# Chunks of 32 tokens instead of 64 in a chunked delta-rule recurrence

### What does this kernel compute?

```python
def rwkv7_mixer(zr, zk, zv, zw, za, zg, w0, w2, a0, a2, g2, k_k, k_a, r_k, ln_w, ln_b):
    ...
    def step(state, inp):
        r_t, w_t, k_t, v_t, kk_t, a_t = inp
        sa = jnp.einsum('bhij,bhj->bhi', state, -kk_t)
        state = (state * w_t[:, :, None, :] + sa[..., None] * (kk_t * a_t)[:, :, None, :]
                 + v_t[..., None] * k_t[:, :, None, :])
        return state, jnp.einsum('bhij,bhj->bhi', state, r_t)

    s0 = jnp.zeros((B, H, N, N), f32)
    _, y = lax.scan(step, s0, (tm(r_h), tm(w_h), tm(k_h), tm(v_h), tm(kk), tm(a_h)))
    y = tm(y)
    mu = jnp.mean(y, axis=-1, keepdims=True)
    var = jnp.mean(jnp.square(y - mu), axis=-1, keepdims=True)
    y = ((y - mu) * lax.rsqrt(var + RWKV_GN_EPS)).reshape(B, S, C) * ln_w + ln_b
    bonus = jnp.sum(r_h * k_h * r_k, axis=-1, keepdims=True) * v_h
    out = (y + bonus.reshape(B, S, C)) * g
```

### Which lines change?

The chunk is 32 tokens instead of 64. The inversion and the running sums have five levels instead of six; the loop that carries the state has four steps per tile instead of two. The masks for pairs of the same chunk follow, and the table of masks is one smaller. In the second tile `finish(0)` still stands behind level 4 (the fifth), which is now the last. The tile stays at 128 tokens.

```diff
-CH = 64
+CH = 32
 NCH = N // CH
-CPT = P // CH
-LEVELS = 6
...
-NCST2 = 2 * P + LEVELS * P + 2 * 16
+NCST2 = 2 * P + 5 * P + 2 * 16
...
-        self.cmask = at(B_CST2 + (2 + LEVELS) * P, 2, 16)
+        self.cmask = at(B_CST2 + 7 * P, 2, 16)
...
-    LEVELS = LEVELS
+    LEVELS = 5
...
             keys_values(0)
-            for c in range(CPT):
-                n = CPT * t + c
+            for c in range(4):
+                n = 4 * t + c
                 rows_ = slice(c * CH, (c + 1) * CH)
                 pe.wait_ge(s["s_kept"].sem, s["s_kept"].at(n + 1))
...
-                if c < CPT - 1:
+                if c < 3:
                     keys_values(c + 1)
...
-        first = (LEVELS + 1) % 2
-        link(v.tensor_scalar(self.c[first], self.c[0], -math.exp(-0.5), None, ALU.mult))
-        for n in range(LEVELS):
-            of, to, d = c[(first + n) % 2], c[(first + n + 1) % 2], 1 << n
+        link(v.tensor_scalar(self.c[0], self.c[0], -math.exp(-0.5), None, ALU.mult))
+        for n in range(5):
+            of, to, d = c[n % 2], c[1 - n % 2], 1 << n
             v.tensor_copy(to[:, :, 0:d], of[:, :, 0:d])
             last = v.tensor_tensor(to[:, :, d:CH], of[:, :, d:CH], of[:, :, 0:CH - d], ALU.add)
-            if n < LEVELS - 1:
+            if n < 4:
                 link(last)
...
-            for c_ in range(CPT):
-                n = CPT * t + c_
+            for c_ in range(4):
+                n = 4 * t + c_
...
-    for n in (1 << i for i in range(LEVELS)):
+    for n in (1, 2, 4, 8, 16):
         parts.append((s // (2 * n) == t // (2 * n)) & (s % (2 * n) < n) & (t % (2 * n) >= n))
```

More of the change, by code:

```diff
@@ L40 @@
 HEADS = 8
-CH = 64
+CH = 32
 NCH = N // CH
-CPT = P // CH
-LEVELS = 6
-assert 1 << LEVELS == CH
 CMP_LEN, CMP_STRIDE = 32, 16
```

### What did one profiled run look like?

One profiled execution on the slowest core, in us unless ns is written; L12 is line 12 of the kernel. 1 busy time (PEld: TensorE's weight loads), 2 busy tenths in 40 slices (PEclk: granted clock), 3 DMA queues, 4 the chain that ended last, 5 costly groups with the idle time before them and its releaser, 6 DMA issues.

```text
span 4818.0 us, 71986 instructions
## 1 busy us (share of the span) xinstructions
PE 4517.5 (94%) x29706; PEld 4061.2 (84%) x29706; DVE 1583.0 (33%) x2975; ACT 1736.9 (36%) x2736; POOL 2710.6 (56%) x1314
## 2 busy tenths in 40 slices
PE   8999999999989899898889999999998889999998
PEld 5777777778778799886788999999876788999998
DVE  2211222032013421344568311114434568211114
ACT  3223322232133243443233444444443233444443
POOL 2343243444444277651176888887751266888886
PEclk9999999999999999988899999999988899999999
DMA  6623365222223144440043355555440032355554
GB/s 252 238 103 95 93 243 208 88 88 97 95 105 106 51 162 172 155 173 1 18 149 110 123 183 183 183 183 188 175 153 1 35 144 98 140 183 183 183 183 153
DMA packets 100147, 659.35 MB, mean 137 GB/s; under 512 B 10464, under 2 KB 16864, under 8 KB 22368
## 3 DMA queue, kind: packets, MB, share of 16 engines
q1 hardware_dynamic: 90000, 638.46, 36.6%
q10 hardware_dynamic: 9936, 17.86, 1.4%
HBM read 646.84 MB, written 9.44 MB: 136 GB/s over the span
## 4 chain that ended last, share of the span: by engine, by line
PE 86%; DVE 8%; ACT 2%; POOL 2%; issue 1%; DMA 1%; SPq 0%; ACTq 0%; DVEq 0%; POOLq 0%
PE ps L250 23%; PE ps L251 23%; PE ps L252 23%; PE ps L2595 3%; PE ps L2391 3%; POOL ring_rest L266 1%; PE ps L405 1%; PE ps L1448 1%; PE ps L1479 1%; DVE arena L2115 1%; PE ps L1801 1%; PE ps L1011 1%; DMA arena<-in_mod_weights 1%; DVE arena L2797 1%; DVE arena L2062 1%
## 5 line engine op out<-in xcount | busy, mean ns | idle before, releaser
L266 POOL TENSOR_TENSOR ring_rest<-ring,rounded 128x1024 fp32r<-128x1024 f32 x992 | 2416.4, 2459 | 1549.1 <-ACT rounded L238 1296.3
L250 PE MATMUL ps<-part,rounded 128*128 128x256 f32 (+1 forms) x5760 | 1841.5, 320 | 100.6 <-POOL ring_rest L266 30.1
L251 PE MATMUL ps<-part,rounded 128*128 128x256 f32 (+1 forms) x5760 | 1828.2, 317 | 0.0
L252 PE MATMUL ps<-part,ring_rest 128*128 128x256 f32 (+1 forms) x5760 | 1826.7, 317 | 0.0
L250 PEld LDWEIGHTS ps<-part,rounded 128*128 128x128 f32 x5760 | 1111.2, 193 | 207.2 <-issue 33.5
L252 PEld LDWEIGHTS ps<-part,ring_rest 128*128 128x128 f32 x5760 | 1110.7, 193 | 69.1
L251 PEld LDWEIGHTS ps<-part,rounded 128*128 128x128 f32 x5760 | 1111.6, 193 | 66.8
L238 ACT ACTIVATE rounded<-ring 128x1024 fp32r<-128x1024 f32 x528 | 528.7, 1050 | 738.1 <-PE ps L252 728.4
L2752 ACT ACTIVATE rounded<-ring 128x1024 fp32r<-128x1024 f32 x464 | 489.0, 1054 | 321.3 <-DMA ring<-in_weights 316.8
L250 PE MATMUL ps<-x_parts,rounded 128*128 128x256 f32 x1984 | 565.1, 285 | 4.8 <-DVE x_parts L583 3.4
L251 PE MATMUL ps<-x_parts,rounded 128*128 128x256 f32 x1984 | 563.6, 284 | 0.0
(11 more groups left out here) (341 smaller groups left out, 4561.7 us busy)
## 6 DMA issues: line engine op xcount, KB each, us to landing
ring<-in_weights SPq DMA_DIRECT2D x528, 1024.0 KB, 4.8
arena<-in_mod_weights SPq DMA_DIRECT2D x72, 1024.0 KB, 7.8
held<-arena ACTq DMA_DIRECT2D x20, 256.0 KB, 5.5
arena<-held SPq DMA_DIRECT2D x20, 256.0 KB, 4.1
arena<-bias_scratch ACTq DMA_DIRECT2D x2, 2048.0 KB, 9.8
bias_scratch<-arena ACTq DMA_DIRECT2D x1, 3072.0 KB, 32.1
x<-in_x SPq DMA_DIRECT2D x1, 2048.0 KB, 10.0
arena<-in_keys ACTq DMA_DIRECT2D x2, 1024.0 KB, 4.7
```

The source lines that it names most:

```text
L250: mm(out, w[0], a[0], start=start, stop=False)
L251: mm(out, w[0], a[1], start=False, stop=False)
L252: return mm(out, w[1], a[0], start=False, stop=stop)
L266: eng.tensor_tensor(c.ring_rest[:, slot, half], c.ring[:, slot, half], c.rounded[:, (self.s0 + r) % ROUNDED, half].bitcast(F32), ALU.subtr ...
```

### How long did it take before?

| | |
|---|---|
| time, median of 3 runs | 4815.97 us (4807.04 to 4819.8) |
| the profiled execution | 4819.8 us, span 4818.0 us |
| mean granted TensorE clock | 0.955 |
| TensorE matmul / weight load busy | 94% / 84% |
| VectorE / ScalarE / GpSimd busy | 33% / 36% / 56% |
| TensorE share of the chain that ended last | 86% |
| granted clock in 2274 to 2280 us, then 2280 to 2289 us | 1.00, then 0.50 |

### Faster or slower?

Run time went up by 0.52%.

The kernel with chunks of 32 tokens takes 4838.19 us (median of 4 runs, 4836.96 to 4841.16) against 4813.57 us before (4 runs, 4807.04 to 4819.8). The ratio is 1.0052, with a 95% interval of 1.0035 to 1.0069: slower by 24.6 us.

A forecast was written before the change was run, and what follows sets the result against it. Bound taken: a serial dependency chain between TensorE, ScalarE and VectorE in each second-network layer, unhidden by weight streams. Credits of 36.8 us against 53.5 us added gave +16.7 us, cut by the clock to about +6: 4822 us, 80% range 4804 to 4838.

The forecast's parts named there:

- 37 us of credit: Serial chain of both layers: inversion levels 25.2 us, normalization moved into VectorE's idle 9.6 us, prefix sums 2 us; together 36.8 us.
- The levels: Triangular inversion: one level of 6.3 us removed in each of four token tiles, 25.2 us, plus 9.6 us from the normalization.
- The running sums: Prefix sums in each layer: they lose a step of about 1 us per layer, 2 us in all.
- The price of a step: State loop: two recurrence steps added per tile, eight in all, at 6.69 us each despite fewer rows, 53.5 us.
- The clock giving back 10 to 12 us: Longer loop leaving clock 0.50 before its end, and faster products after the inversion: 5 to 6 us gained for each.
- The strongest way out on the fast side: State loop: full clock for about half the added steps, some 4.5 us each; additions cost 40 us, time about 4800 us.
- The slow side that was named: State loop stays at half clock, with VectorE's small updates stretched by GpSimd's work: 4835 us.

### Why was the prediction wrong?

The forecast was 4822 us, 6 us slower than the 4816 us known then and within 0.3% of it, from 37 us of credit, 53.5 us of cost and some 11 us given back by TensorE's clock. Measured were 24.6 us more (4838.19 us against 4813.57 us), to the slow side and just past the upper end of the range.

**The main cause.** The change trades four serial levels of the inversion for eight serial steps of the state loop, and a step costs as much with 32 tokens as with 64: 6.64 us against 6.69 us. The four loops (two tiles of 128 tokens in each of two layers) with their output products became 55.5 us longer, and the stretches up to the last subtraction 34.7 us shorter. With the 2.6 us that the running sums gave, that is 18.2 us of loss; another 5.7 us came from stretches in which TensorE has the same work in both kernels. The two largest of these, the attention products ahead of the stage and the stage's tail, show another granted clock than before. Each side was run alone. With four steps and all six levels the kernel took 4873.68 us, 60.7 us more than before; with five levels and two steps 4782.74 us, 30.3 us less. What halving the chunk saves is one short level per tile; what it adds is two rounds of TensorE and VectorE waiting for each other.

**The levels: right.** The forecast was 25.2 us for four levels at 6.3 us each and 9.6 us for the first tile's normalization, which would move into an idle of VectorE, 34.8 us together. The traces show 13.3 us in the first tiles and 21.4 us in the second, 34.7 us. VectorE's idle ahead of the loop in the second tile shrank to 0.56 us.

**The running sums: right, with a consequence that was missed.** They were forecast to lose a step of about 1 us per layer, and gave 1.3 us. But between them and the stage lie attention products of another mixer, which the change leaves alone. VectorE's earlier end let TensorE start them after a wait of 6.2 us instead of 7.5 us, and in the first layer the clock stayed low longer (0.51 in 2172 to 2194 us, where the kernel before had 0.98 in 2177 to 2195 us): a group of eight products took 3.78 us instead of 1.99 us, and the attention stretch 87.98 us instead of 78.81 us. In the second layer the same shift saved 2.5 us. The sum is +6.7 us in the traces, more than a quarter of the loss. With a redundant step that made VectorE's preparation, of which the sums are a part, 23.8 us long again instead of 22.5 us, the stretches went back to 78.81 and 80.67 us.

**The price of a step: right for the steps, short by the products behind them.** Eight steps at 6.69 us, 53.5 us, were forecast. The steps alone grew by 52.1 us and the output products behind them by 3.4 us. In second tiles these took 2.1 us longer each: before, the granted clock was 0.90 over the last 4 us of them, after the change 0.69 (first layer).

**The clock giving back 10 to 12 us: wrong, and this is the step that failed.** Two terms were assumed. First, a longer loop would leave the half clock before its end (5 to 6 us). It did not: the granted clock was 0.50 (1.2 GHz; 1.00 is 2.4 GHz) through all four steps of all four loops and rose only in the output products behind the loop, as it did with two steps. A step therefore kept the price that it has at half clock, 6.64 us in the first tiles. The low level did not end after a time, as assumed; in both kernels it ended in the output products, which wait for no other engine and which four steps put off. Second, the products between inversion and loop should gain 5 to 6 us: they gained 2.6 us (3.4 us in second tiles, 0.8 us lost in first ones). The stage's tail lost 3.1 us in return: in its first 5 us the granted clock was 0.69, against 1.00 before (first layer). All stretches in which TensorE's work is unchanged, the attention products among them, together cost 5.7 us where some 11 us of gain were forecast. That swing of 16 to 17 us is most of the miss (24.6 us against 6 us).

The strongest way out on the fast side, half of the added steps at 4.5 us and about 4800 us in all, rested on the same wrong reading. Its sum does not come out either: four added steps at 6.69 us and four at 4.5 us are 45 us, not 40, and with 37 us of credit and 5 to 6 us for the products after the inversion that is about 4818 us. The slow side that was named, a loop that stays at half clock with VectorE's updates stretched by GpSimd, 4835 us, came nearest. Its first half came true. Its second half was already in the kernel before: two decay products took 4.29 us beside GpSimd with two steps per tile and 4.33 us with four, once in each second tile.

A full-clock step does exist: it takes 4.10 us when six extra products are put into TensorE's waits ahead of the loop. In the changed kernel the clock then fell as the second step began (first tile, first layer), while in the kernel before both steps of the first tiles ended in time. With that help the changed kernel came to 4821.75 us and the kernel before to 4785.74 us. So the clock, once it is up, favours the short loop: the loss grew from 24.6 us to 36 us, or 39 us by the two ratios.

The Trainium skill, page "TensorE: Matmul & The Clock Gate", Part 1, describes a default, throttled state of 1.2 GHz that activity of TensorE releases to 2.4 GHz. The traces agree on the two levels (0.50 and 1.00). What the profile counts as busy did not bring the full clock back: from 2282 to 2309 us, in the first state loop of the changed kernel, TensorE was busy all the time and the granted clock was 0.50.

**What stays open.** Why the clock does not rise in the state loop was not separated: its products have waits for VectorE between them, and part of them use 32 or 64 rows of the array. Whether the six extra products help by closing the waits or only by being more work was not separated either. Nor was it tested what keeps the clock low for longer in the attention stretch, only that 1.3 us of preparation switches it in the first layer. In the second layer something else has a part too: with the extra products in the changed kernel, and the same preparation of 22.5 us, that stretch took 85.01 us instead of 78.25 us. The chain's traces differ by 23.9 us and the timed medians by 24.6 us, but the interval of the times runs from 17 to 33 us, so this agreement is partly luck.

### What carries over to other kernels?

In a chunked recurrence on one core, price a chunk size by its serial steps: if a step is bound by products of full width and hand-overs between engines, it does not shrink with the chunk, and a smaller chunk pays off only if the logarithmic part that it shortens costs more per level than the steps it adds. Here one level of 6.3 us went for two steps of 6.64 us. Do not count on the clock to return within such a loop; look at which work it returned in. And after any change of a microsecond or two ahead of a run of small products, compare the granted clock of the stretch behind it as well.

### What did the runs show of the hardware?

- The granted clock followed the program reproducibly: two profiles of the kernel before gave 1713.81 and 1713.80 us for the same chain, and the first layer's attention stretch came out at 78.80 or 78.81 us in each of the five profiles in which VectorE's preparation ahead of it took 23.8 us, and at 87.98 or 87.99 us in the three in which it took 22.5 us.
- 1.3 us more work on VectorE made the following stretch of 88.0 us 9.2 us shorter. TensorE's wait ahead of it went from 6.21 to 7.49 us, and its first group of eight wide products from 3.78 to 1.99 us.
- Six extra products of 128 columns per tile, issued into TensorE's waits, made the kernel before about 30 us faster (4785.74 us, ratio 0.9937): in the first tiles a step of the state loop fell from 6.69 to 4.10 us, in the second tiles from 8.8 to 6.0 us.
- The two decay products of a step (64x256 each) took VectorE 0.85 us together, and 4.3 us in the step during which GpSimd ran its 128x1024 operations of about 2.4 us each, in both kernels.
- A granted clock of 0.50 lasted through a serial loop of two steps as through one of four (12 and 25 us in the first tile), in all eight loops of the two kernels, and ended in the output products behind it.
